# Causal masks of the sparse attention written into PSUM by ScalarE and VectorE instead of added by mask matmuls

### Which function is being tuned?

```python
qr = apply_rope(q, cos, sin); ks = apply_rope(k_slc, cos, sin); kw = apply_rope(k_win, cos, sin)
...
s = jnp.einsum('bqgjd,bqgnld->bqgjnl', qb, kg) * scale
s = jnp.where(mask[:, :, :, None], s, NEG_INF)        # causal
p = jax.nn.softmax(...); o_slc = einsum(p, vg)
...
s = jnp.einsum('bqgjd,bkgd->bqgjk', qb, kb) * scale
s = jnp.where(mask[None, :, None, None, :], s, NEG_INF)   # causal, window of 512
p = jax.nn.softmax(s, axis=-1); o_win = einsum(p, vb)
...
o = g[..., 0:1] * o_cmp + g[..., 1:2] * o_slc + g[..., 2:3] * o_win
```

### What was edited?

From unit 2 on no mask matmuls are issued. A tile `zc` of 640 bf16 columns is built once (384 zeros, then `causal` twice). After the exponentials of unit s (1 <= s < 31) ScalarE drains and copies 512 columns of `zc` into bank 0 and 256 into bank 2; VectorE copies 512 into bank 1 behind `unit_gate(s)`. These copies, not the exponentials, now free the banks, and the scores of unit s + 1 add to what they find there. `unit_gate` waits for a count of its own (`u_exp`), which the last exponential raises.

```diff
+        zc = at("zc", 74, [P, 5 * P], BF16)
...
+                    if s >= 2:
+                        for n, (i, b, o) in enumerate(UNIT):
+                            if n != 2:
+                                bank_free("nsa", b, s)
+                            last = parts(i, b, o, False, n != 1)
+                            if n != 1:
+                                last.then_inc(full[b], 1)
+                        return
                     bank_free("nsa", 0, s)
...
-                        if i != 2:
-                            last.then_inc(free[b], 1)
+                        if s in (0, 31):
+                            if i != 2:
+                                last.then_inc(free[b], 1)
+                        elif i == 1:
+                            last.then_inc(u_exp, 1)
+                    if 1 <= s < 31:
+                        ac.wait_ge(z_set, 1)
+                        scalar.drain()
+                        scalar.copy(ps[0][:], zc[:, 0:512]).then_inc(free[0], 1)
+                        scalar.copy(ps[2][:, 0:256], zc[:, 256:512]).then_inc(free[2], 1)
...
-                    for b in range(3):
-                        ve.wait_ge(free[b], FREED["nsa"][b] + s + 1)
+                    if s in (0, 31):
+                        for b in range(3):
+                            ve.wait_ge(free[b], FREED["nsa"][b] + s + 1)
+                    else:
+                        ve.wait_ge(u_exp, s)
                     vector.reciprocal(ugg[:, s % 2, :], usum[:, s % 2, :])
                     vector.drain()
                     vector.tensor_tensor(ugg[:, s % 2, :], ugg[:, s % 2, :], gates[:, :, 3 * h + 1 + m], ALU.mult).then_inc(u_gate, 1)
+                    if 1 <= s < 31:
+                        vector.tensor_copy(ps[1][:], zc[:, P:5 * P]).then_inc(free[1], 1)
...
                 unit_max(0)
+                vector.memset(zc[:, 0:3 * P], 0.0)
+                vector.tensor_copy(zc[:, 3 * P:4 * P], causal)
+                vector.tensor_copy(zc[:, 4 * P:5 * P], causal).then_inc(z_set, 1)
                 turn_query(7)
```

More of the change, by code:

```diff
@@ L362, in program @@
         u_prob = sem("u_prob")
+        u_exp = sem("u_exp")
+        z_set = sem("z_set")
         u_hi = sem("u_hi")
```

### What did one profiled run look like?

One profiled execution on the slowest core, in us unless ns is written; L12 is line 12 of the kernel. 1 busy time (PEld: TensorE's weight loads), 2 busy tenths in 40 slices (PEclk: granted clock), 3 DMA queues, 4 the chain that ended last, 5 costly groups with the idle time before them and its releaser, 6 DMA issues.

```text
span 1984.6 us, 25302 instructions
## 1 busy us (share of the span) xinstructions
PE 1966.2 (99%) x10027; PEld 1661.6 (84%) x10027; DVE 1031.9 (52%) x1587; ACT 806.3 (41%) x1471; POOL 269.9 (14%) x280
## 2 busy tenths in 40 slices
PE   9999999999999999999999999999999999999998
PEld 7888988888888888888988788888888888888887
DVE  6766665555353222333563768877765543222333
ACT  6542543333343222333333763566663342222332
POOL 1001000000000000000003542477860000000000
PEclk9999999999999999999999999999999999999999
DMA  6331333333223333332453144211225323332332
GB/s 206 103 107 61 110 106 96 95 96 98 99 91 106 96 96 95 96 98 83 126 153 113 47 154 144 77 54 49 64 83 194 113 80 109 97 96 95 96 96 74
DMA packets 60102, 201.15 MB, mean 101 GB/s; under 512 B 8305, under 2 KB 8337, under 8 KB 59602
## 3 DMA queue, kind: packets, MB, share of 16 engines
q1 hardware_dynamic: 56082, 184.58, 29.7%
q0 software_dynamic: 3904, 14.97, 2.2%
HBM read 180.12 MB, written 8.39 MB: 95 GB/s over the span
## 4 chain that ended last, share of the span: by engine, by line
PE 91%; DVE 3%; ACT 2%; POOL 1%; issue 1%; DVEq 1%; DMA 1%; POOLq 0%; SPq 0%; ACTq 0%
PE ps L709 27%; PE ps L711 26%; PE ps L710 26%; PE ps L1240 1%; PE ps L1278 1%; PE ps L1277 1%; PE ps L1220 1%; PE ps L1221 1%; PE ps L1147 1%; POOL PU L665 1%; ACT XN L1404 1%; PE ps L892 1%; DVE XN L1932 1%; PE ps L806 1%; PE ps L870 0%
## 5 line engine op out<-in xcount | busy, mean ns | idle before, releaser
L1892 DVE TENSOR_TENSOR Wl<-raw,Wh 128x1024 fp32r<-128x1024 f32 x307 | 377.9, 1233 | 689.8 <-ACT Wh L1371 688.4
L709 PE MATMUL ps<-HTh,Wh 128*128 128x512 f32 (+1 forms) x1712 | 641.4, 375 | 2.4 <-DVE gst L2488 1.0
L711 PE MATMUL ps<-HTh,Wl 128*128 128x512 f32 (+1 forms) x1712 | 636.8, 372 | 0.0
L710 PE MATMUL ps<-HTl,Wh 128*128 128x512 f32 (+1 forms) x1712 | 636.5, 372 | 0.0
L1371 ACT CAST Wh<-raw 128x1024 fp32r<-128x1024 f32 x307 | 321.8, 1051 | 734.2 <-DMA raw<-in_w_all 734.1
L709 PEld LDWEIGHTS ps<-HTh,Wh 128*128 128x128 f32 x1712 | 322.6, 188 | 56.8 <-issue 1.9
L711 PEld LDWEIGHTS ps<-HTh,Wl 128*128 128x128 f32 x1712 | 322.4, 188 | 56.3
L710 PEld LDWEIGHTS ps<-HTl,Wh 128*128 128x128 f32 x1712 | 322.7, 188 | 53.1
L709 PE MATMUL ps<-Wh,Yh 128*128 128x512 f32 (+1 forms) x532 | 206.5, 388 | 0.0
L711 PE MATMUL ps<-Wh,Yl 128*128 128x512 f32 (+1 forms) x532 | 206.2, 388 | 0.0
L710 PE MATMUL ps<-Wl,Yh 128*128 128x512 f32 (+1 forms) x532 | 206.1, 387 | 0.0
(11 more groups left out here) (303 smaller groups left out, 2272.2 us busy)
## 6 DMA issues: line engine op xcount, KB each, us to landing
raw<-in_w_all SPq DMA_DIRECT2D x307, 512.0 KB, 3.6
swp_d<-qkd SPq DMA_DIRECT2D x64, 64.0 KB, 2.9
g_dram<-gst SPq DMA_DIRECT2D x16, 256.0 KB, 3.9
ring<-g_dram POOLq DMA_DIRECT2D x16, 256.0 KB, 3.6
X<-in_x SPq DMA_DIRECT2D x4, 512.0 KB, 5.5
swp_r<-qkr SPq DMA_DIRECT2D x16, 128.0 KB, 3.6
gpre<-in_g_pre POOLq DMA_DIRECT2D x4, 512.0 KB, 4.2
Kh<-Kh SPq DMA_DIRECT2D x16, 128.0 KB, 2.3
```

What stands on the lines that cost most here:

```text
L709: tensor.matmul(dst, a_hi, b_hi, start=start, stop=False)
L710: tensor.matmul(dst, a_hi, b_lo, start=False, stop=False)
L711: return tensor.matmul(dst, a_lo, b_hi, start=False, stop=stop)
L1892: vector.tensor_tensor(Wl[:, s, :], raw[:, s, :], Wh[:, s, :], ALU.subtract).then_inc(w_lo, 1)
```

### How long did it take before?

| | us |
|---|---|
| median of 3 runs | 1987.63 (1986.86 to 1989.82) |
| the profiled execution, its own time | 1986.43 |
| its span in the trace | 1984.6 |
| busy in the span: PE, DVE, ACT, POOL | 1966.2, 1031.9, 806.3, 269.9 |

### What did the forecast say?

PE was taken as today's bound, the ScalarE-VectorE loop 14.1 us shorter; the change makes that loop the bound. Stage +15.1, ahead +0.8 and +0.6, behind -1.1: +15.4 on 1986.4, so 2002 us, range 1993 to 2007.

### Did it help?

Slower: a run takes 0.75% more time than it did.

The changed kernel takes 2002.37 us (median of 5 runs, 2002.05 to 2003.94); before, timed beside it, took 1986.86 (5 runs, 1986.58 to 1989.82). The ratio is 1.0075, with a 95% interval from 1.0064 to 1.0086: slower, by about what the prediction gave. The profiled execution took 2002.05 us, its span is 2000.3.

The account below looks back on a forecast made before the run.

Parts of the forecast that it names:

- the loop: Exponentials, gate, low parts, next maxima on ScalarE and VectorE, without PE: 177.5 us over 29 turns, against 191.6 measured.
- What the masks cost PE: Three mask matmuls in each of 30 units: 0.29 us a unit, 8.7 in all, 8.4 in the 29 turns.
- ScalarE's delay of 1.01 a turn: Drain and two copies start ScalarE's cast or split 0.89 us after the exponentials' end instead of 0.12 before it.
- The column rule: Lower limit of ScalarE's delay: the drain costs nothing and only the 768 copied columns count, 0.65 us a turn.
- the full durations: Upper limit of ScalarE's delay: copies follow at 0.62 and 0.41 us and the drain costs 0.2 more, 1.41 a turn.
- the delay of 0.83: If ScalarE writes PSUM faster than SBUF, each copy's fixed 0.10 us might go: delay 0.83, total 1997, less slow.
- VectorE's copy hidden: VectorE's bank 1 copy, 0.6 us between gate and low parts, is covered because the low parts wait longer for ScalarE's cast.
- The turns: From one unit's reciprocal R to the next: short 5.92 us, with `head_sum` 6.73, with a split 7.74, with both 8.55.
- VectorE's split in the split turns: Where a weight chunk begins, VectorE's split follows ScalarE's and holds the low parts for 1.37 us, to R + 3.20.
- Around the stage: Outside R(2) to R(31): +0.8 us for unit 0's low parts, +0.6 for building `zc`, -1.1 behind R(31).
- PE's idle time: Sign to look for: PE idles some 0.8 us a turn, first at the first score matmul, waiting for ScalarE.
- The total: Whole kernel: +15.4 us on the profiled execution's 1986.4, 2001.8, given as 2002 us.

Follow-up runs that it names:

- the idle copies: Kernel of before, masks by matmul, plus a ScalarE drain and two copies (512 and 256 columns) into unused SBUF between exponentials and casts: 1999.52 us, ratio 1.0081.

### Why the prediction came out right, and where it did not

**PE is the bound before, the loop close behind: right for the stage as a whole.** Without masks PE's need is about 181.5 (183.2 said), and moving the splits gave the kernel of before nothing. Turn by turn it was closer than the 0.49 us a turn of the prediction says: the loop already set the 13 turns with a split (6.64 and 7.50 without masks, 6.70 and 7.50 with them).

**What the masks cost PE: right.** 0.28 a unit measured, 0.29 predicted.

**ScalarE's delay of 1.01 a turn: right.** 0.12 + 0.91 = 1.03, from a drain of 0.08 and spacings of 0.52 and 0.31; predicted 0.06, 0.52, 0.31. The column rule (0.65) and the full durations (1.41) were both out.

The Trainium skill ("VectorE: DVE Perf Modes", on the TRN2 errata) gives ScalarE a larger fixed latency from SBUF than from PSUM. The durations agree: into SBUF 512 columns last 0.62 us from SBUF and 0.58 from a bank (L1807 and L1812 of the idle copies). The Trainium skill ("ScalarE: Activation LUTs", step by step) calls PSUM the faster destination. The traces agree in the duration alone: the copies last 0.59 and 0.37 us into a bank, 0.62 and 0.40 into SBUF (f32 written there, bf16 here), but follow each other at the same 0.52. What the loop pays is the spacing, and the delay of 0.83 that the second rule would have given did not come.

**VectorE's copy hidden: right.** Without the copy the stage takes 203.55 us, and with one more copy ahead of it 203.55 as well.

**The turns.** Short 5.92 and with `head_sum` 6.73 predicted, 5.92 and 6.73 measured (6.69 in the runs without the stretch at the lower clock). The short one's parts moved: the low part starts 1.49 after R instead of 1.38, and R comes 0.03 after the exponentials' end instead of 0.14: in every kernel here whose gate waits for one count it is 0.03 (medians), in every one whose gate waits for three it is 0.13.

**The term that was mis-sized: VectorE's split in the split turns.** "holds the low parts for 1.37" was taken from a split that ran 1.44 us beside GpSimd's weighing. After, on VectorE:

```profile
1365.03 1.23 DVE L1911 TENSOR_TENSOR Wl<-raw,Wh 128x1024 fp32r<-128x1024 f32 x1 [0.93 <-ACT Wh L1382]
1366.18 0.68 DVE L2497 TENSOR_TENSOR AUl<-ps,AUh 128x512 fp32r<-128x512 f32 x1
```

and on GpSimd in the same turn:

```profile
1363.60 5.26 POOL L668 TENSOR_SCALAR PU<-PU,ugg 128x512 f32<-128x512 f32 x4 [0.52 <-DVE ugg L2491]
```

The split holds the low parts for 1.15, and the weighing takes 5.26 instead of 4.28 in a turn without a split. GpSimd has room for it, so 13 turns came out at 7.58 and 8.30 instead of 7.74 and 8.55, and the stage at +12.4 instead of +15.1. ScalarE's copies alone, with no bank written, give the same turns: it is the later start of the split. After, in 12 of the 13 turns, it begins 0.12 to 0.15 before the weighing's first instruction ends and takes 1.22 to 1.23; with one more copy on ScalarE it begins 0.3 into the second one and takes 1.34 to 1.35 there, which is why the turns with a split grew more there than the 0.41 of the short ones.

**Around the stage.** Ahead of R(2) 0.8 us instead of 1.4: 0.7 behind R(0) (0.8 said), but building `zc` added 0.15 up to R(0) where 0.6 was counted. Behind R(31) -0.5 instead of -1.1: unit 31's transposes still start 5.48 after R(31) (1488.34 - 1482.86, predicted 4.9), as its weighing took 4.92 instead of 4.28.

**PE's idle time: half of what was said.** The rows give 0.40 us a turn (11.6 in 29 turns) where 0.8 was the sign to look for. Against PE's need of 181.5 the stage holds 22.5 us more, 0.78 a turn. The rows hide part of it: a gate step's matmul lasts 0.39 us and the next starts 0.23 behind it (1339.65 and 1339.88), so the first 0.16 us of a wait stand as busy.

**The total is closer than its terms, by luck.** Like for like the change costs 12.7 us, against 15.4 predicted. That 2002 was hit to 0.4 us is because the profiled execution of before, from which the sum starts, had the short start and that of after the long one, 3 us that nobody predicted and that belong to neither kernel.

### What carries over to other kernels?

Before work is moved from a busy engine to idle ones, find the loop that runs through the idle ones alone, take its length from a turn in which the busy engine was not late, and compare: here 14 us of room stood against 29 us of added work. An engine that idles 2.4 us a turn can have none of it where the work is put, and the same copies pay once something else leaves that loop. And compare executions that began alike before a term of 3 us is explained; here the records of the granted clock tell them apart.

### What did the runs show of the hardware?

**VectorE and GpSimd hold each other up, and in most places the one that is second pays.** VectorE's subtraction of two SBUF operands took 1.22 to 1.23 us alone, 2.22 when GpSimd's two-operand instruction had started 0.15 us ahead of it; its end lies 1.08 behind GpSimd's (1314.44 + 1.29 = 1315.73, 1316.81). The 128x4 multiply lasted 0.99 instead of 0.17 and ended at 1342.75, GpSimd's instruction at 1342.72; that one had begun 0.33 behind VectorE's split and taken 2.07 instead of 1.29 itself. In after GpSimd pays: the weighing's second instruction starts at 1365.15, 0.12 behind VectorE's split, and takes 2.22 us where it takes 1.24 in a turn without a split. The Trainium skill ("SBUF — State Buffer", who interferes with whom) has a VectorE instruction with two SBUF inputs contend with GpSimd's reads, the one that starts first blocking the other whole. These three places agree. The splits of before do not: 12 of the 13 in the stage, that of the earlier trace rows among them, began 0.33 us into the weighing's first instruction, which lasts 1.57, and took 1.43 to 1.45, some 0.2 more than alone; a wait for the end of that instruction would have made it some 2.5. What is different there stays open.

**One program begins in several ways.** The same four matmuls of the kernel of before took 1.98 us in one execution and 3.78 in another, as the granted clock reached 1.00 (2.4 GHz) at 4.8 us in the one and at 12.9 in the other, with PE busy from 1.6 us on in both. What decides it stays open.

**The clock can fall within a busy stage.** In after it stood at 0.50 for 3.4 us, from 1348.9, after a wait of 1.82 us of PE that ended at 1347.38; ten transposes then took 2.33 us instead of 1.25. In the run with the idle copies, waits of up to 2.2 us left it at 1.00. Of the other profiles one has such a stretch in the stage (one more copy on ScalarE, 3.4 us from 1352.4). What makes the clock fall stays open.
